# Nineteen bf16 products into an unread PSUM bank taken out of the router stage of a two-block transformer kernel

## The chip, the cores and the metric

The kernel runs on one core of a Trainium2 chip. The time is device microseconds from launch to end; three runs of the kernel before were timed, and one more execution was recorded by the hardware profiler. The core has five engines that work side by side and signal each other with semaphores: PE (TensorE, matrix products, with a weight load ahead of each), DVE (VectorE), ACT (ScalarE), POOL (GpSimd) and SP, which only issues transfers here.

## The reference

The input is one sequence of 256 tokens by 1024 features. Three layers are computed: sparse attention with a squared-ReLU MLP, gated linear attention with a second MLP, and a last layer that mixes a gated delta rule with a spatial gating unit, followed by a mixture of experts. Only the way from that mixer to the experts matters here:

```
h = layer_norm_2(DEEPNORM_ALPHA * h + mix, ln1_g, ln1_b)
group_logits  = t @ router_group_w + router_group_b          # 4 groups, top 1
expert_logits = t @ router_expert_w + router_expert_b        # 16 experts, top 2 in the group
...
h = silu(einsum("td,edf->tef", t, expert_w_gate)) * einsum("td,edf->tef", t, expert_w_up)
y = einsum("tef,efd->td", h * combine, expert_w_down)
```

## The kernel before, in words

Each engine has its own program, written by hand in the order in which it runs; nothing is scheduled by a planner. An engine stops at a wait_ge until a semaphore has reached a number. PE writes to the eight banks of PSUM: `claim` waits until the bank's earlier user has read it out, `close` lets the last product of a bank signal that the bank is full.

The weights come in pieces of 1 MB through a ring. ACT rounds a piece to its high half (`w_hi`), DVE subtracts to get the low half (`w_lo`), and PE multiplies high by high, high by low and low by high. A slot of the ring is loaded again once DVE has made its low half.

The stage around the change lies between the output projection of the mixer and the experts. The 256 tokens stand in two tiles of 128, called t = 0 and t = 1. In this order:

- `sums_to_router` (L842) makes the last products of the projection (L457 to L459). While PE does that for t = 1, the router of t = 0 is put in between.
- For t = 1 nothing is left to put in between, and the router's steps follow each other. DVE adds the residual to the projection's result (`res`, L1580). `routed_transposes(1)` turns `res` (L823), ACT copies it out of PSUM (L2656), `router_logits(1)` multiplies by the router's weights of 20 columns (L832), ACT copies the logits out (L2663), and `logits_by_token(1)` turns them back (L839).
- DVE finds the group of each token (L2124 to L2129, `in_group`). PE counts with eight-column and four-column products how many tokens go before each (L1469 to L1477, bank `rank`). From these DVE works out the first group (L2169, for which SP waits before it issues the loads of the experts' weights) and the place of each token; it writes the places as a matrix of zeros and ones (`placed`, L2178, shown as tile `expert`).
- `gathered` (L867) multiplies the rows by that matrix, high halves (`r_hi`, shown as `o_hi`) and low halves (`r_lo`, shown as `o_lo`, made by DVE at L2119), in 32 products of 256 columns. ACT and DVE copy the result out (L2680, L2185), and ACT then rounds the first expert weights (L2686). After that the products of the experts start (L448, L453).

`kept_busy(n)` (L1455) issues n products of a bf16 identity with a 0/1 mask, 512 columns wide, into bank 5. They wait for nothing, signal nothing, and nothing reads bank 5 before it is written anew. There are five calls, with 3, 2, 1, 4 and 9 products.

Of the kernel before, what the change touches and what calls it, by code (L numbers as in the profile page):

```python
# [12 lines left out]
P = 128  # L13
# [27 lines left out]
def build(nc, A, out):  # L41
# [3 lines left out]
    with ExitStack() as ctx:  # L45
        def sb(name, shape, dt=F32):
            return ctx.enter_context(nc.sbuf_tensor(name, shape, dt))
# [3 lines left out]
        def S(name):  # L51
            if name not in sems:
                sems[name] = ctx.enter_context(nc.semaphore(name))
            return sems[name]


        PS = ctx.enter_context(nc.psum_tensor("PS", [P, 8, BANK], F32))
# [11 lines left out]
        identb = sb("identb", [P, P], BF16)  # L69
        maskb = sb("maskb", [P, P], BF16)  # L70
# [261 lines left out]
        def out_bank(t, half):  # L332
            return ((6, 7), (0, 2))[t][half]

        index = {name: n for n, (name, _) in enumerate(chunks)}

        split = [name for name, _ in chunks if name != "cmp_w1"]
# [38 lines left out]
        def claim(pe, name, bank):  # L376
            n = used[bank]
            used[bank] += 1
            use[name] = bank, n
            if n:  # L380
                pe.wait_ge(S(f"evac{bank}"), n)
            return PS[:, bank, :]

        def close(ins, name, chunk=None):
            bank, n = use[name]
            ins.then_inc(S(f"full{bank}"), 1)
            pieces_for[name] = reached[0]
            filled_by[name] = len(filled)
            if chunk is not None:
                release[chunk] = f"full{bank}", n + 1  # L390
# [23 lines left out]
        def _(pe):  # L414
            passed = [0]
            mm = nc.tensor.matmul
# [398 lines left out]
            def routed_transposes(t):  # L815

                for half in range(2):
                    read_out(pe, ("m4", t, half))
                for b in range(2):
                    ps = claim(pe, ("rT", t, b), 4 + 2 * t + b)  # L820
                    for i in range(4):
                        k = 4 * b + i
                        ins = nc.tensor.transpose(ps[:, i * P:(i + 1) * P], by_k(res[:, t])[:, k, :], ident[:])  # L823
                    close(ins, ("rT", t, b))

            def router_logits(t):

                ps = claim(pe, ("lT", t), 0)[0:20, 0:P]
                for b in range(2):
                    read_out(pe, ("rT", t, b))  # L830
                    for k in range(4 * b, 4 * b + 4):
                        ins = mm(ps, w_rt[:, k, :], e_xT[:, k, t * P:(t + 1) * P], start=k == 0, stop=k == KT - 1)  # L832
                close(ins, ("lT", t))

            def logits_by_token(t):

                read_out(pe, ("lT", t))
                ps = claim(pe, ("rl", t), 1)
                close(nc.tensor.transpose(ps[:, 0:20], e_lT, ident[0:20, 0:20]), ("rl", t))  # L839

            def sums_to_router():

                n = [None] * 4
                for i in (1, 2, 3):
                    pe.wait_ge(S("o_split"), TT + 2 + 4 + 4 + 1 + i)
                    n[i] = take(("sout", i))
                    for half in range(2):
                        ins = row_products(n[i], 2 * i, 0, half, False, i == 3)
                        if i == 3:
                            close(ins, ("m4", 0, half))  # L850
                for half in range(2):
                    for i in (1, 2, 3):
                        if (half, i) == (0, 3):
                            routed_transposes(0)
                        elif (half, i) == (1, 2):
                            router_logits(0)
                        elif (half, i) == (1, 3):
                            logits_by_token(0)
                        ins = row_products(n[i], 2 * i, 1, half, False, i == 3)
                        if half and i < 3:  # L860
                            spent(ins, ("sout", i))
                    close(ins, ("m4", 1, half), ("sout", 3) if half else None)
# [244 lines left out]
            for t in range(TT):  # L1107
                claim(pe, ("o", t), t)
                for g in range(2):
                    for i in range(4):  # L1110
                        mm(PS[:, t, i * P:(i + 1) * P], a_vc2[:, i, 64 * g:64 * g + P], a_pcT[:, g, t, :],
                           start=(g + i == 0), stop=False, skip_group_check=True)
# [93 lines left out]
            for h in range(4):  # L1206
                ps = claim(pe, ("go", h), nxt())
                for e in range(2):
                    for t in range(TT):
                        ins = mm(ps[:, e * T + t * P:e * T + (t + 1) * P], c_v[:, t, h * T + e * P:h * T + (e + 1) * P], c_at[:, t, h, :],  # L1210
                                 start=(t == 0), stop=(t == 0), skip_group_check=True)
# [240 lines left out]
            ps = claim(pe, "rc", 4)  # L1452
            ins = mm(ps[:, 0:40], ones[:], w_rc[:].rearrange("p a n -> p (a n)"), start=True, stop=True)
            close(ins, "rc")
            def kept_busy(n):  # L1455

                for _ in range(n):
                    mm(PS[:, 5, :].rearrange("p (a b) -> p a b", a=4), identb[:], maskb[:].unsqueeze(1).broadcast_to([P, 4, P]), start=True, stop=True)

            sums_to_router()  # L1460
            kept_busy(3)
            routed_transposes(1)
            kept_busy(2)
            router_logits(1)
            kept_busy(1)
            logits_by_token(1)
            kept_busy(4)
            ps = claim(pe, "rank", 4)
            mm(ps[:, 0:12].rearrange("p (a g) -> p a g", a=3)[:, 0:2], onesb[:], start_of[:].unsqueeze(1).broadcast_to([P, TT, GROUPS]),  # L1469
               start=True, stop=False, skip_group_check=True)  # L1470
# [5 lines left out]
            for o, last in ((4, trib), (8, onesb)):  # L1476
                ins = mm(ps[:, o:o + 4], last[:], in_group[:, 1], start=False, stop=True, skip_group_check=True)  # L1477
            close(ins, "rank")
            kept_busy(9)
            pe.wait_ge(S("placed"), 1)  # L1480
            pe.wait_ge(S("r_hi"), TT)
            for j in range(4):
# [1391 lines left out]
        def _(sp):  # L2874
# [60 lines left out]
            for n, (name, parts) in enumerate(chunks):  # L2935
# [9 lines left out]
                if n == 0:  # L2945
                    (_, src, _), = parts
                    for h, name in enumerate(("first_weights", "weights0")):
                        dst = ring[:, 0, h * PIECE // 2:(h + 1) * PIECE // 2].rearrange("p (k n) -> p k n", n=W)
                        sp.dma_start(dst, src[:, h * KT // 2:(h + 1) * KT // 2, :]).then_inc(S(name), 16)
                    continue  # L2950
                if name[0] in ("gu", "ed"):
                    if first_group is None:
                        sp.wait_ge(S("first_known"), 1)
                        first_group = sp.value_load(first[0:1, 0:1], min_val=0, max_val=GROUPS - 1)
                    for what, (e, k0), (kn, _) in parts:
                        load_expert(what, e, k0, kn, ring_at(n), first_group)
                    continue
# [38 lines left out]
```

## Time and profile before

| | us |
|---|---|
| three runs | 1170.41, 1170.54, 1172.81 |
| median | 1170.54 |
| profiled execution, its own time | 1170.01 |
| span of the profiled execution | 1168.3 |
| mean granted clock of TensorE | 0.999 of full |
| PE busy | 1145.7 (98%) |
| DVE busy | 819.4 (70%) |
| ACT busy | 625.9 (54%) |

The span goes from the first instruction to the last; 1.7 us of the profiled time lie around it. The durations of products overlap, because they are pipelined: a product of 512 columns is recorded with 0.38 us, and the next one starts 0.22 us after it. So the distance between starts tells how fast PE streams. The granted clock is given as a share of 2.4 GHz, 0.5 being the lower level of 1.2 GHz.

### The profile page before, as it was taken

How to read it: one execution, taken by the hardware profiler on the slowest of the kernel's cores; microseconds unless marked ns; L12 is line 12 of the kernel's file. 1: busy time of each engine (PE TensorE's matmuls, PEld its weight loads, DVE VectorE, ACT ScalarE, POOL GpSimd, SP SyncE). 2: the span in 40 equal slices, each digit the busy share in tenths (PEclk: the TensorE clock that was granted, in tenths of full speed). 3: DMA queues.
4: the chain of work that ended last, by engine and by line, in shares of the span. 5: the costliest groups of instructions: out<-in, count | busy, mean ns of one | idle time of the engine just before them, and what ended most of it. 6: DMA issues, size and time to landing. Idle time of an engine off the chain costs nothing.

```text
span 1168.3 us, 16603 instructions
## 1 busy us (share of the span) xinstructions
PE 1145.7 (98%) x6669; PEld 994.5 (85%) x6669; DVE 819.4 (70%) x1042; ACT 625.9 (54%) x782; POOL 154.1 (13%) x137
## 2 busy tenths in 40 slices
PE   8999999999999999999999999999999999999997
PEld 8988888888889888888889999889988768888775
DVE  6467876666964788666697953597267677568987
ACT  5474633433565454434456744774476326457763
POOL 8600310000410022000032040003110000000000
PEclk9999999999999999999999999999999999999999
DMA  9824565655465446655534331443156308669990
GB/s 267 192 72 144 163 229 186 198 187 192 124 202 181 135 153 221 213 180 182 195 118 167 134 108 56 156 150 123 59 176 218 129 10 279 217 217 331 360 351 36
DMA packets 138477, 204.74 MB, mean 175 GB/s; under 512 B 14131, under 2 KB 97810, under 8 KB 138402
## 3 DMA queue, kind: packets, MB, share of 16 engines
q1 hardware_dynamic: 136178, 195.79, 51.4%
q0 software_dynamic: 2224, 7.90, 2.0%
q8 instruction: 53, 0.87, 0.3%
q14 instruction: 22, 0.18, 0.1%
HBM read 202.63 MB, written 1.05 MB: 174 GB/s over the span
## 4 chain that ended last, share of the span: by engine, by line
PE 80%; DVE 8%; DMA 4%; ACT 3%; SPq 3%; issue 1%; DVEq 0%; ACTq 0%
PE PS L448 20%; PE PS L453 14%; PE PS L676 11%; PE PS L488 9%; PE PS L646 8%; DVE w_lo L1553 3%; PE PS L1334 2%; ACT w_hi L2277 2%; DMA ring<-in_expert_w_up 2%; PE PS L592 2%; SPq L2964 2%; PE PS L1347 2%; DVE st L1582 1%; PE PS L1259 1%; DVE res L1580 1%; DMA ring<-in_a_w_in 1%
## 5 line engine op out<-in xcount | busy, mean ns | idle before, releaser
L1553 DVE TENSOR_TENSOR w_lo<-ring,w_hi 128x2048 fp32r<-128x2048 f32 x170 | 402.0, 2372 | 132.4 <-ACT w_hi L2277 130.1
L2277 ACT ACTIVATE w_hi<-ring 128x2048 fp32r<-128x2048 f32 x169 | 322.9, 1914 | 167.3 <-PE PS L453 108.5
L448 PE MATMUL PS<-w_hi,o_hi 128*128 128x512 f32 x340 | 133.3, 392 | 1.5 <-DVE o_lo L1821 1.1
L448 PE MATMUL PS<-w_hi,o_lo 128*128 128x512 f32 x340 | 132.8, 390 | 0.0
L2289 ACT ACTIVATE AR<-PS 128x512 f32<-128x512 f32 x100 | 55.7, 597 | 94.9 <-PE PS L1334 38.1
L488 PE MATMUL PS<-x_both,w_hi 128*128 128x512 f32 x448 | 106.1, 389 | 0.0
L488 PEld LDWEIGHTS PS<-x_both,w_hi 128*128 128x128 f32 x448 | 84.1, 188 | 17.5
L453 PE MATMUL PS<-w_lo,o_hi 128*128 128x512 f32 x340 | 85.6, 389 | 0.0
L453 PE MATMUL PS<-x_both,w_lo 128*128 128x256 f32 x656 | 85.4, 283 | 0.2 <-DVE w_lo L1691 0.2
L453 PEld LDWEIGHTS PS<-x_both,w_lo 128*128 128x128 f32 x656 | 83.4, 191 | 2.5 <-DVE w_lo L1691 0.4
L676 PE MATMUL PS<-w_hi,x_both 128*128 128x512 f32 x320 | 84.5, 400 | 0.2 <-DVE x_both L2080 0.2
L448 PEld LDWEIGHTS PS<-w_hi,o_hi 128*128 128x128 f32 x340 | 63.9, 188 | 15.6 <-DVE o_lo L1821 1.5
L2830 POOL TENSOR_TENSOR xt<-res,gb 128x1024 f32<-128x1024 f32 x8 | 31.3, 3914 | 340.8 <-DVE o_lo L1821 185.8
L453 PEld LDWEIGHTS PS<-w_lo,o_hi 128*128 128x128 f32 x340 | 63.8, 188 | 13.3
L448 PEld LDWEIGHTS PS<-w_hi,o_lo 128*128 128x128 f32 x340 | 64.0, 188 | 12.4
L646 PE MATMUL PS<-x_both,w_hi 128*128 128x256 f32 x512 | 70.5, 288 | 0.0
L2428 ACT ACTIVATE AR<-PS 128x256 f32<-128x256 f32 x56 | 21.5, 385 | 88.0 <-PE PS L453 88.0
L676 PEld LDWEIGHTS PS<-w_hi,x_both 128*128 128x128 f32 x320 | 57.9, 188 | 11.3 <-issue 0.9
L646 PEld LDWEIGHTS PS<-x_both,w_hi 128*128 128x128 f32 x512 | 64.5, 192 | 2.8 <-issue 2.7
L2022 DVE TENSOR_TENSOR AR<-AR,PS 128x512 f32<-128x512 f32 x24 | 16.5, 688 | 47.6 <-PE PS L1347 35.9
L448 PE MATMUL PS<-w_hi,expert 128*128 128x512 f32 x192 | 49.6, 400 | 0.0
L448 PE MATMUL PS<-x_both,w_hi 128*128 128x256 f32 x384 | 48.7, 285 | 0.0
(504 smaller groups left out, 1993.3 us busy)
## 6 DMA issues: line engine op xcount, KB each, us to landing
ring<-in_mlp_w SPq DMA_DIRECT2D x64, 1024.0 KB, 5.4
ring<-in_w_in SPq DMA_DIRECT2D x32, 1024.0 KB, 6.6
ring<-in_c_w_in SPq DMA_DIRECT2D x12, 1024.0 KB, 5.3
ring<-in_expert_w_gate SPq DMA_DIRECT2D x24, 512.0 KB, 5.0
ring<-in_expert_w_up SPq DMA_DIRECT2D x24, 512.0 KB, 6.3
ring<-in_expert_w_down SPq DMA_DIRECT2D x11, 1024.0 KB, 7.2
ring_e<-in_expert_w_down SPq DMA_DIRECT2D x5, 1024.0 KB, 7.2
ring<-in_a_w_in SPq DMA_DIRECT2D x4, 1024.0 KB, 8.5
```

The costliest lines, as they stand in the source:

```text
L448: mm(out, a, b, start=first and i == 0, stop=False, skip_group_check=True)
L453: return mm(out, a, b, start=False, stop=last, skip_group_check=True)
L488: mm(ps, wh[:, k, m * P:(m + 1) * P], x_both[:, :, k, :], start=k == 0, stop=False, skip_group_check=True)
L592: ins = mm(ps[t], x_[:, KT // 2 * b + k, t * P:(t + 1) * P], w[:, k, :], start=first and k == 0, stop=last and k == KT // 2 - 1, skip_grou ...
L646: ins = mm(ps[j][:, o], (wl if low else wh)[:, k, c], x_[:, KT // 2 * half + k, :], start=(half, low, m, k, h) == (0, 0, 0, 0, 0), stop=(h ...
L676: ins = mm(ps[j], a_[:, KT // 2 * half + k, c], (wl if low else wh)[:, k, :], start=(half, low, k, h) == (0, 0, 0, 0), stop=half == 1 and ...
L1334: ins = mm(ps[:, h * P:(h + 1) * P], s_Bl[:, t, h, :], s_Ti[:, t, h, :], start=True, stop=True)
L1347: ins = mm(ps[:, h * P:(h + 1) * P], s_R[:, t, h, :], s_Y[:, t, h, :], start=True, stop=True)
L1553: v.tensor_tensor(w_lo[:, m % PARTS], ring_at(index[split[m]]), w_hi[:, m % PARTS].bitcast(F32), ALU.subtract)\
L2277: a(w_hi[:, m % PARTS], ring_at(index[split[m]]), ACT.Copy).then_inc(S("hi_split"), 1)
L2289: evacuated(a(out, ps if in_ is None else in_(ps), func, scale=scale), name)
L2830: after(gp.tensor_tensor(xt[:, t, :], res[:, t, :], gb[:, 0, :], ALU.mult))
```

## The change

The helper `kept_busy` and its five calls are taken out. Nothing else is edited; below this place the line numbers are lower by 10.

```
             close(ins, "rc")
-            def kept_busy(n):
-
-                for _ in range(n):
-                    mm(PS[:, 5, :].rearrange("p (a b) -> p a b", a=4), identb[:], maskb[:].unsqueeze(1).broadcast_to([P, 4, P]), start=True, stop=True)
-
             sums_to_router()
-            kept_busy(3)
             routed_transposes(1)
-            kept_busy(2)
             router_logits(1)
-            kept_busy(1)
             logits_by_token(1)
-            kept_busy(4)
             ps = claim(pe, "rank", 4)
...
             close(ins, "rank")
-            kept_busy(9)
             pe.wait_ge(S("placed"), 1)
```

On PE, from the last product of the projection to the first of the gathering, the program of the changed kernel against that of before reads as follows. L1458 is the product in `kept_busy`, L823, L832 and L839 are the router's steps of t = 1, L1469 to L1477 the counting.

```order
 L459 MATMUL PS<-w_hi,o_lo 128x512
-L1458 MATMUL PS<-maskb,identb 128x512 x3
 L823 MATMUL PS<-ident,res 128x128 x8
-L1458 MATMUL PS<-maskb,identb 128x512 x2
 L832 MATMUL PS<-AR,w_rt 20x128 x8
-L1458 MATMUL PS<-maskb,identb 128x512
 L839 MATMUL PS<-ident,AR 128x20
-L1458 MATMUL PS<-maskb,identb 128x512 x4
```

The other 13 products stood around the counting; of the changed kernel alone, the same place reads:

```order
1499 L839 MATMUL PS<-ident,AR 128x20
1500 L1460 MATMUL PS<-start_of,onesb 128x8
1501 L1463 MATMUL PS<-in_group,trib 128x4
1502 L1465 MATMUL PS<-in_group,onesb 128x4 x2
1503 L1468 MATMUL PS<-in_group,trib 128x4
1504 L1468 MATMUL PS<-in_group,onesb 128x4
1505 L867 MATMUL PS<-expert 128x256
1506 L867 MATMUL PS<-expert,o_hi 128x256
```

The order of all that is left is as before; on DVE, ACT, POOL and SP no instruction moves.

## Rows read from the trace of the kernel before

**Rows 1.** The page's head and its row of the granted clock in 40 slices.
```profile
span 1168.3 us, 16603 instructions
...
PEclk9999999999999999999999999999999999999999
```

**Rows 2.** Chain that ended last, router of t = 1: start us, us, what.
```profile
953.75 0.66 PE PS L1458 x3
...
955.71 0.43 PE PS L1458 x2
956.15 1.88 PE PS L832 x16
958.02 0.32 PE PS L1458
...
962.22 1.14 DVE o_lo L2119
...
966.51 0.60 ACT x_both L2680
```

**Rows 3.** One line's instructions, L1458: duration ns min/median/max, first and last start us.
```profile
L1458 PE MATMUL PS<-maskb,identb x19: 377/379/390, 953.6 to 961.6; 128*128 128x512 bf16 x19
```

**Rows 4.** Timeline 953 to 969: start us, us, engine, line, what [idle before <-releaser].
```profile
953.86 0.69 DVE L1580 SCALAR_TENSOR_TENSOR res<-xt,PS 128x512 f32<-128x512 f32 x1 [0.51 <-PE PS L459]
...
954.65 1.06 PE L823 MATMUL PS<-ident,res 128*128 128x128 f32 x8 [0.24 <-issue]
...
955.37 0.60 ACT L2656 ACTIVATE AR<-PS 128x512 f32<-128x512 f32 x1 [4.66 <-PE PS L823]
...
956.12 1.91 PE L832 MATMUL PS<-AR,w_rt 128*20 128x128 f32 x16
...
958.06 0.27 ACT L2663 ACTIVATE AR<-PS 20x128 f32<-20x128 f32 x1 [1.42 <-PE PS L832]
...
958.38 0.23 PE L839 MATMUL PS<-ident,AR 20*128 20x20 f32 x1
...
959.57 0.23 DVE L2129 TENSOR_SCALAR in_group<-AR 128x4 bf16<-128x4 f32 x1
...
959.85 0.18 PE L1477 MATMUL PS<-in_group,trib 128*128 128x4 bf16 x1 [0.19 <-DVE in_group L2129]
...
959.91 2.10 PE L1458 MATMUL PS<-maskb,identb 128*128 128x512 bf16 x9
...
961.60 0.61 DVE L2178 TENSOR_SCALAR expert<-slot_no,AR 128x256 fp32r<-128x256 f32 x2
...
962.27 0.39 PE L867 MATMUL PS<-expert 128*128 128x256 f32 x1 [0.25 <-DVE expert L2178]
...
968.10 4.04 PE L448 MATMUL PS<-w_hi,x_both 128*128 128x512 f32 x16 [1.17 <-ACT w_hi L2686]
```

**Rows 5.** One line's instructions each, the transposes at the kernel's start and in the router.
```profile
L1004 PE MATMUL PS<-ident,xt x16: 272/421/444, 4.6 to 7.8; 128*128 128x128 f32 x16
...
L823 PE MATMUL PS<-ident,res x16: 270/272/299, 944.8 to 955.4; 128*128 128x128 f32 x16
```

**Rows 6.** Timeline, the last products of the kernel.
```profile
1160.16 0.62 PE L988 MATMUL PS<-expert 128*128 128x512 f32 x2
```

**Rows 7.** Busy time by stretch: from:to us, length, engines (instructions), granted clock, DMA share, GB/s.
```profile
1161.40:1164.80 3.40, 0.00 (x0) 0.00 (x0) 3.26 (x7) 0.29 (x1) 0.00 (x0) 1.00 0.04 13
1164.80:1168.30 3.50, 0.00 (x0) 0.00 (x0) 0.96 (x2) 0.00 (x0) 0.00 (x0) 0.51 0.40 150
...
963.40:966.90 3.50, 3.50 (x28) 3.33 (x28) 2.69 (x5) 1.83 (x4) 0.00 (x0) 1.00 0.95 291
...
1050.00:1100.00 50.00, 50.00 (x224) 40.37 (x223) 45.02 (x33) 38.71 (x34) 0.00 (x0) 1.00 0.99 342
```

**Rows 8.** Waits of PE between 969 and 1155 us: us in total, times, longest.
```profile
PE PS L448 <- ACT expert L2720: 0.6, 1, 0.6
PE PS L448 <- ACT w_hi L2277: 0.4, 1, 0.4
```

## Prediction

> **What bounds the kernel now.** I read the page first: the span is 1168.3 us and the granted clock is full in each of the 40 slices [rows 1]. Then the chain of waits in the router's stretch [rows 2], the timeline of the same stretch [rows 4], the line of the removed products [rows 3], and last the two places at which the clock is not full, the kernel's start and its end [rows 5 to 7]. The reader is to see in the timeline that from 953.6 to 962.3 us PE is not the engine that sets the pace. DVE and ACT hand one small step to the next, and PE answers. The 19 products fill what is left: they start between 953.6 and 961.6 [rows 3]. The chain charges six of them to the path, with 0.66, 0.43 and 0.32 us, 1.41 in all [rows 2]. That charge has to be tested place by place, because a chain that goes back along an engine names whatever stood there last.
>
> **The change part by part.** Each removed product streams for about 0.22 us. Nine of them, with the 0.38 us of the last, take 2.10 [rows 3, 4], so eight distances are 1.72 and one is 0.215; 19 are 4.1 us of PE's time. What is behind each group, and what that would have waited for anyway:
>
> - Three before the transposes L823. These start at 954.65; DVE's `res`, which they read, ends at 953.86 + 0.69 = 954.55. The step of 0.1 us is a semaphore and a weight load. Gain 0.
> - Two before the logits L832. These start at 956.12. Their first operand is ACT's copy, which ends at 955.37 + 0.60 = 955.97. With the same 0.1 they could start at 956.06. Gain up to 0.06 us, and it is on the path, since the rest of the router follows.
> - One before L839, which starts at 958.38, 0.05 after ACT's copy of the logits ends (958.06 + 0.27 = 958.33). Gain 0.
> - Four before the counting. The counting products that close the bank wait for `in_group` of t = 1, which ends at 959.57 + 0.23 = 959.80, and start at 959.85. Gain 0.
> - Nine before the gathering. It starts at 962.27; the matrix it reads is ready at 961.60 + 0.61 = 962.21. The nine are through at 959.91 + 2.10 = 962.01. Gain 0.
>
> All these are [rows 4]. So as work the products cost 0.06 us, between 0 and the 1.41 us that the chain charges; I take 0.06, since five pairs of rows say the same.
>
> What they cover is the other part. Take them out, and PE has between the end of L832 (956.12 + 1.91 = 958.03) and the gathering (962.27) only the transpose L839, of 20 columns, and six counting products of eight or four columns [rows 4]: 4.24 us with next to no work. What such a stretch does to the clock, the trace shows once. The last product of the kernel ends at 1160.16 + 0.62 = 1160.78 [rows 6]. PE then does nothing, the clock reads 1.00 until 1164.8, and 0.51 in what follows, which is the lower level, 1.2 GHz [rows 7]. So 4.0 us of idleness behind busy work was enough once. In the new kernel the quiet stretch is 4.24 us, as long as that, though with seven tiny instructions in it, and ahead of it PE is less busy than it is at the end. I therefore take a fall as likelier than not, near 962 to 963.5 us.
>
> The price of a low clock is seen at the start. The 16 transposes L1004 come after 4.6 us of idleness; they start from 4.6 to 7.8, 0.213 us apart, with a median of 421 ns and one, the fastest, of 272. The same shape in the router, L823, has a median of 272 ns [rows 5], and its eight instructions in 1.06 us are (1.06 - 0.27) / 7 = 0.113 apart [rows 4]. The low clock doubles the distance, and it lasted about 3.1 us of steady products before it went up. (The profile's clock reads full there; the distances tell otherwise.)
>
> The page "TensorE: Matmul & The Clock Gate" of the Trainium skill (Part 4: PE-mode transpose) says that transposes do not count as activity for the clock as other products do. Here the rows disagree: the clock went up behind 15 transposes and nothing else [rows 5]. If the page were right, the eight of L823 would not hold the clock either, and it could fall before L832, which is the long fall priced as a rival below.
>
> Now the loss. The first four gathering products have room: DVE's low half ends at 962.22 + 1.14 = 963.36 [rows 2], and four products at the low clock, from 962.27, take 0.46 us more than their 0.46 and are through before it. From 963.4 on 28 products fill 3.5 us [rows 7], and ACT's copy (966.51) and the experts' first product (968.10, after 1.17 us of idleness) hang on them [rows 2, 4]. If the clock is low for 3.1 us from 963.4, PE does 1.55 us of work in that time, and the loss is 1.55 us. If it fell at 962.1, most of a microsecond of the low stretch lies before 963.4, and the loss is 0.9. If it falls only at 964, all of it hits work again. I take 1.5 us. Bounds: 0 (no fall) below, and above the whole block at half speed, 28 x 0.12 = 3.3 us, with a part of L448.
>
> Does the loss reach the end? Behind 968 PE waits for others only 1.0 us in all until 1155 [rows 8]; it is itself what frees the ring, so a late PE makes late transfers. Nothing there takes the loss up, except perhaps the 0.4 us in front of one L448 wait for weights.
>
> Sum against the profiled execution: 1170.01 - 0.06 + 1.5 = 1171.45. The median of the runs is 0.53 above that execution, so the forecast is 1172.0 us, 0.12% above the median of before.
>
> **The rivals.**
>
> No fall: the seven small instructions count as work, or the stretch isn't quiet for long enough. For it: there is no gap without an instruction above 2.4 us (959.9 to 962.3), where the end of the kernel has 4.0. Against it: there is hardly any work in them. Time 1170.54 - 0.06 = 1170.5. The same time comes out where the loss is taken up later: transfers run at a share of 0.99 from 1050 to 1100 [rows 7], and if they and not PE set the pace there, a delay ahead of them vanishes. Against that, PE is busy for 50.00 of these 50 us.
>
> The long fall, the one on the slower side. The router's matrix work from 953.4 on is thin too: transposes and products with 20 columns of weights [rows 4]. If that is too little to hold the clock, it falls between 956 and 958, doubles a part of the 1.88 us of L832 (up to +1.9), and comes back only after the gathering has run wholly at half speed (+3.3). Half of the first and all of the second is +4.2, so 1174.7. The same class holds a fall near 963 from which the clock needs twice the 3.1 us to rise: the block at half speed, +3.3, so 1173.8. It is slower by over 0.2% once the clock is low for more than 4.7 us of work on the path.
>
> The products do cost what the chain charges: 1.41 us are won and the clock stays, 1169.1. Against it stand the five pairs of rows. Bank 5 is written by them while others are read; no row shows a step slowed by that.
>
> **How the numbers follow.** One short fall 0.45 (1171.4 to 1172.6), no fall or a loss taken up 0.30 (1170.2 to 1170.8), a long fall 0.20 (1172.9 to 1175.5), a gain of the chain's charge 0.05. The boundary of 0.2%, about what a measurement of this kernel tells from no change, is 2.34 us: 1168.2 and 1172.9. The long fall lies above it, with a little of the short one: 0.21 slower. Hardly anything lies below: 0.02 faster. The rest, 0.77, is the same. The range goes from 1170.1, which takes in the case without a fall, to 1174.2, which cuts off about half of the long falls. What the fall costs can differ from run to run, since its moment needn't be the same in each.
>
> **What would show it.** In the profile of the changed kernel: a mean granted clock below 0.999, and a clock near 0.5 in a stretch that begins between 961 and 965; the gathering products 0.23 apart instead of 0.12, and L448 starting 1 to 1.7 us later against L832's end. Up to 962.3 each step of router, copies and counting should stand within 0.1 us of where it was. A granted clock that stays full would show the first rival; one that falls before L832 is done, the long fall. Wrong altogether would be a router stage that is shorter by a microsecond or more.

## The result and the profile after

Without the nineteen products the kernel takes 1173.12 us (median of 12 runs, 1171.89 to 1175.52), against 1171.07 us (12 runs, 1170.07 to 1172.81) of the kernel before on the same chip: a ratio of 1.0019, 95% interval 1.0011 to 1.0026. It is slower by about 2 us. The forecast was 1172.0 and a loss of 1.5. The profiled execution took 1171.89 us, its span is 1170.2 and its mean granted clock 0.997. Its span is 1.9 us longer than that of before: 0.58 us arise ahead of the edit, 0.99 in the stage around it and 0.34 behind it. So one profile shows what the stage lost, and the medians show what the kernel lost.

The router's timeline of the changed kernel answers to [rows 4]. Columns are start us, us, engine, line, what, and in brackets the idle time before it. Lines are lower by 10 than before, for all that stands behind the edit.

```profile
954.44 0.69 DVE L1570 SCALAR_TENSOR_TENSOR res<-xt,PS 128x512 f32<-128x512 f32 x1 [0.51 <-PE PS L459]
...
955.23 1.06 PE L823 MATMUL PS<-ident,res 128*128 128x128 f32 x8 [0.90 <-issue]
...
956.70 1.91 PE L832 MATMUL PS<-AR,w_rt 128*20 128x128 f32 x16 [0.40 <-ACT AR L2646]
...
958.96 0.23 PE L839 MATMUL PS<-ident,AR 20*128 20x20 f32 x1 [0.36 <-ACT AR L2653]
...
960.43 0.18 PE L1468 MATMUL PS<-in_group,trib 128*128 128x4 bf16 x1 [1.05 <-DVE in_group L2119]
...
962.18 0.62 DVE L2168 TENSOR_SCALAR expert<-slot_no,AR 128x256 fp32r<-128x256 f32 x2
...
962.85 0.58 PE L867 MATMUL PS<-expert 128*128 128x256 f32 x1 [2.21 <-DVE expert L2168]
...
969.67 4.00 PE L448 MATMUL PS<-w_hi,x_both 128*128 128x512 f32 x16 [1.17 <-ACT w_hi L2676]
```

This execution reaches the transposes L823 at 955.23, that of before at 954.65 [rows 4]. Those 0.58 us come from ahead of the edit and are no effect of it. From there, distances are what counts. L823 to L832 is 1.47 us in both, L832 to the gathering 6.15 (before 962.27 - 956.12 = 6.15). So no step of the router is earlier or later within its stretch. From the first gathering product to the experts' first product it was 968.10 - 962.27 = 5.83 us; now it is 969.67 - 962.85 = 6.82. The whole loss of the stage, 0.99 us, lies in the gathering.

The busy time by stretch of the same execution says why. Columns are those of [rows 7]; the figure that matters stands behind the five engines, the granted clock.

```profile
959.00:962.00 3.00, 0.58 (x7) 0.37 (x7) 2.45 (x18) 1.06 (x1) 0.00 (x0) 1.00 0.00 0
962.00:965.00 3.00, 2.15 (x8) 1.94 (x9) 2.56 (x6) 0.60 (x1) 0.00 (x0) 0.62 0.50 158
965.00:968.00 3.00, 3.00 (x23) 3.00 (x23) 1.78 (x3) 1.20 (x2) 0.00 (x0) 0.81 0.87 236
968.00:971.00 3.00, 1.83 (x10) 1.27 (x9) 1.40 (x3) 2.91 (x4) 0.00 (x0) 1.00 1.09 366
```

A mean of 0.62 over 3 us, of levels 1.0 and 0.5, is 2.28 us at the low one; 0.81 is 1.14 us. They lie together: the clock was low from 962.72 to 966.14, and the products show it. From 964.36 they start 0.21 us apart, and from 966.24 on 0.12:

```profile
965.65 0.41 PE L867 MATMUL PS<-expert,o_hi 128*128 128x256 f32 x1
...
965.86 0.41 PE L867 MATMUL PS<-expert 128*128 128x256 f32 x1
...
966.36 0.28 PE L867 MATMUL PS<-expert,o_lo 128*128 128x256 f32 x1
...
966.48 0.28 PE L867 MATMUL PS<-expert 128*128 128x256 f32 x1
```

The chain of waits after has ACT's copies and idle time ("issue") where [rows 2] had the removed line. Columns: start us, us, what.

```profile
954.33 0.90 issue
955.23 0.64 PE PS L823 x4
...
955.95 0.61 ACT AR L2646
...
958.64 0.28 ACT AR L2653
...
962.85 5.20 PE PS L867 x28
968.07 0.60 ACT x_both L2670
```

Behind the gathering PE waits as before, 0.6 us for the hidden rows of an expert and 0.8 instead of 0.4 for one piece of weights (waits of PE from 969 us on, answering to [rows 8]):

```profile
PE PS L448 <- ACT w_hi L2267: 0.8, 1, 0.8
PE PS L448 <- ACT expert L2710: 0.6, 1, 0.6
```

### The profile page after: what moved, and what is told of

Read it like the earlier page. It is cut to its first block, busy times and chain, and to the rows that moved or that the text cites. A ratio compares the mean times of both kernels' runs of the same rounds, so it can differ in the third digit from the quotient of the medians.

```text
span 1170.2 us, 16565 instructions
## 1 busy us (share of the span) xinstructions
PE 1143.7 (98%) x6650; PEld 995.4 (85%) x6650; DVE 819.6 (70%) x1042; ACT 625.2 (53%) x782; POOL 155.0 (13%) x137
## 4 chain that ended last, share of the span: by engine, by line
PE 79%; DVE 9%; DMA 4%; SPq 3%; ACT 3%; issue 1%; DVEq 0%; ACTq 0%
PE PS L448 19%; PE PS L453 14%; PE PS L676 10%; PE PS L488 9%; PE PS L646 8%; DVE w_lo L1543 3%; ACT w_hi L2267 2%; PE PS L1334 2%; PE PS L592 2%; PE PS L1347 2%; SPq L2954 1%; DMA ring<-in_expert_w_up 1%; DMA ring_e<-in_expert_w_up 1%; DVE st L1572 1%; PE PS L1259 1%
## 5 line engine op out<-in xcount | busy, mean ns | idle before, releaser
L448 PE MATMUL PS<-w_hi,o_hi 128*128 128x512 f32 x340 | 133.3, 392 | 1.9 <-DVE o_lo L1811 1.1
L448 PE MATMUL PS<-w_hi,o_lo 128*128 128x512 f32 x340 | 132.8, 391 | 0.0
L448 PEld LDWEIGHTS PS<-w_hi,o_hi 128*128 128x128 f32 x340 | 63.9, 188 | 15.9 <-DVE o_lo L1811 1.5
L448 PEld LDWEIGHTS PS<-w_hi,o_lo 128*128 128x128 f32 x340 | 64.0, 188 | 12.6
L448 PE MATMUL PS<-w_hi,expert 128*128 128x512 f32 x192 | 49.6, 400 | 0.0
L448 PE MATMUL PS<-x_both,w_hi 128*128 128x256 f32 x384 | 48.7, 285 | 0.0
```

The costliest lines, as they stand in the source:

```text
L448: mm(out, a, b, start=first and i == 0, stop=False, skip_group_check=True)
```

## The experiments

The theory: the products cost nothing as work and keep TensorE's clock up; without them it falls in the quiet stretch between the logits and the gathering, and the gathering pays. The rivals: that any of the nineteen is enough or that the thin work ahead of the logits matters as much; that an instruction now and then is enough; that it isn't the clock but a shifted load or copy.

**e1: the last two groups alone.** Thirteen products remain, those between the logits and the gathering.

```
             sums_to_router()
-            kept_busy(3)
             routed_transposes(1)
-            kept_busy(2)
             router_logits(1)
-            kept_busy(1)
             logits_by_token(1)
             kept_busy(4)
```

> Of the five groups the last two (4 and 9 products) stay, the first three (3, 2, 1) go. Theory (the change costs 2 us because the clock falls in the quiet stretch between the logits' products and the gathering): the thirteen stand in that stretch, so the clock stays full and the 28 gathering products stay 0.12 us apart. Time within 0.3 us of before, at best 0.06 below it; mean clock 0.999. Rival A (any of the nineteen counts, since the router's own thin work ahead of them is what lets the clock fall): the clock falls before the logits' products or in them, time 1 to 3 us above before. Rival B (the difference isn't the clock but the moved timing of loads and copies around the router): between before and the changed kernel, 0.6 to 1.4 us above before, whatever the clock.

Measured: 1172.08 us (11 runs), ratio 1.0008, interval 0.9999 to 1.0017. The profile has the clock at 1.00 throughout the stage, and the gathering as in before:

```profile
959.00:962.00 3.00, 2.81 (x18) 1.41 (x19) 2.45 (x18) 1.06 (x1) 0.00 (x0) 1.00 0.00 0
962.00:965.00 3.00, 2.35 (x15) 1.64 (x14) 2.80 (x7) 0.60 (x1) 0.00 (x0) 1.00 0.47 159
...
956.71 1.91 PE L832 MATMUL PS<-AR,w_rt 128*20 128x128 f32 x16 [0.40 <-ACT AR L2653]
...
962.87 0.39 PE L867 MATMUL PS<-expert 128*128 128x256 f32 x1 [0.25 <-DVE expert L2175]
```

The logits to the gathering is 6.16 us, with the first six products or without them. In the profile the mechanism came out as the theory had it. The median, 1.3 us above before, was higher than it allowed, so the same kernel was timed again (e6).

**e2: the first three groups alone.**

```
             logits_by_token(1)
-            kept_busy(4)
             ps = claim(pe, "rank", 4)
...
             close(ins, "rank")
-            kept_busy(9)
             pe.wait_ge(S("placed"), 1)
```

> The first three groups (3, 2, 1) stay, the last two (4 and 9) go. Theory: PE's stretch between the logits and the gathering is as quiet as in the changed kernel, so the clock falls there: gathering products 0.21 us apart for part of the block, time 1.5 to 2.5 us above before, like the changed kernel. Rival A (the thin work ahead counts as much): the fall is avoided or halved, 0 to 1 us above before. Rival B: half of the difference, about 1 us above before.

Measured: 1173.43 us (11 runs), ratio 1.0020, interval 1.0010 to 1.0029, like the changed kernel. In the profile the clock is low in all of the gathering but its last five products, where the changed kernel's first profile had more than half of them at the full clock. Its stretches, and half of the block's products (min/median/max ns, first and last start):

```profile
962.00:965.00 3.00, 2.79 (x11) 2.58 (x12) 2.34 (x5) 0.60 (x1) 0.00 (x0) 0.50 0.72 208
965.00:968.00 3.00, 3.00 (x16) 3.00 (x16) 0.99 (x2) 1.20 (x2) 0.00 (x0) 0.50 0.94 259
968.00:971.00 3.00, 1.84 (x11) 1.55 (x11) 1.38 (x2) 2.28 (x3) 0.00 (x0) 0.94 1.07 370
...
L867 PE MATMUL PS<-expert x16: 279/415/582, 962.2 to 968.8; 128*128 128x256 f32 x16
```

Ten of the 11 runs have a mean clock of 0.995 to 0.997. One, the fastest (1171.79 us), has 0.998 and may have had no fall. So six products ahead of the stretch do not keep the clock up. Whether that is because of their place or because they are only six, this run does not tell; no run put six products into the quiet stretch or nine ahead of it.

**e3: nineteen products of 8 columns.**

```
-                    mm(PS[:, 5, :].rearrange("p (a b) -> p a b", a=4), identb[:], maskb[:].unsqueeze(1).broadcast_to([P, 4, P]), start=True, stop=True)
+                    mm(PS[:, 5, 0:8], identb[:], maskb[:, 0:8], start=True, stop=True)
```

> All nineteen products stay where they are, as instructions with their weight loads, but each streams 8 columns instead of 512. Theory (what keeps the clock is work in the array): it falls as without them, 1.5 to 2.5 us above before. Rival (an instruction now and then is enough to keep it): the clock stays full, time within 0.3 us of before.

Measured: 1172.35 us (11 runs), ratio 1.0013, interval 1.0004 to 1.0022, and a mean clock of 0.995 or 0.997 in each of the 11 runs. All nineteen instructions are there, and the clock falls:

```profile
L1458 PE MATMUL PS<-maskb,identb x19: 166/166/180, 953.6 to 960.1; 128*128 128x8 bf16 x19
...
962.00:965.00 3.00, 2.71 (x11) 2.51 (x12) 2.35 (x5) 0.60 (x1) 0.00 (x0) 0.50 0.71 218
```

So nineteen instructions with their weight loads are not enough; with the same number, places and order, 512 columns kept the clock up and 8 did not. The rival is out.

**e4: the changed kernel again**, with no edit.

> The changed kernel once more, for a second profile. Theory (one fall, whose moment differs from execution to execution): ratio to before 1.001 to 1.0026 again, and a low stretch of the granted clock that begins anywhere between 958 and 965 us, not necessarily at 962.7 as in the first profile; the gathering block is lengthened by half of the part of the low stretch that falls on it. Rival (the fall is tied to an instruction of the program): it begins at the same place of the program within 0.2 us, as in the first profile, 0.2 us ahead of the first gathering product.

Measured: 1172.49 us (11 runs), ratio 1.0015, interval 1.0006 to 1.0024. In this profile the low stretch is another one. It begins at 961.24 (0.55 over 2.4 us is 2.16 us at the low level) and holds to 968.06:

```profile
956.00:961.00 5.00, 2.53 (x23) 1.94 (x23) 4.52 (x19) 2.05 (x5) 0.00 (x0) 1.00 0.00 0
961.00:963.40 2.40, 1.04 (x4) 0.93 (x4) 2.26 (x8) 0.00 (x0) 0.00 (x0) 0.55 0.12 40
963.40:968.00 4.60, 4.60 (x22) 4.51 (x22) 2.08 (x5) 1.79 (x3) 0.00 (x0) 0.50 0.92 295
968.00:971.00 3.00, 1.83 (x12) 1.54 (x12) 1.39 (x2) 2.35 (x3) 0.00 (x0) 0.99 1.05 358
...
970.25 4.00 PE L448 MATMUL PS<-w_hi,x_both 128*128 128x512 f32 x16 [1.17 <-ACT w_hi L2676]
```

The fall comes 1.1 us ahead of the first gathering product (962.36) here, 0.13 ahead of it in the first profile. So it isn't tied to an instruction, and its price differs: 970.25 - 962.36 = 7.89 us to the experts against 5.83, a loss of 2.06 instead of 0.99.

**e5: the kernel before against itself.**

> The kernel before, unchanged, timed against itself. Theory: ratio 1.0000 with an interval of 0.001 to either side, mean clock 0.998 to 0.999 in every run. It shows how far two series of one kernel lie apart, by which the 1.3 us of the kernel with thirteen products is to be judged. Rival (its median was truly 1.3 us above before): then this control lies within 0.3 us and the thirteen products above 1 us once more.

Measured: 1170.91 us (11 runs) against 1170.94 (35 runs), ratio 1.0002, interval 0.9993 to 1.0011. Two series of one kernel are told apart from about 1 us on, by this interval; e1 and e6, one kernel as well, lie 1.3 and 0.1 us above their before.

**e6: the last two groups alone, again**, the kernel of e1.

> The last two groups (4 and 9) alone, timed again. Its profile had the router stage and the gathering as long as before, its median was 1.3 us above before with an interval that holds 0. Theory (the rest is spread between executions): ratio within 0.0005 of 1, clock 0.998 or 0.999 in nearly all runs. Rival (the clock falls in some executions because of the quiet pieces ahead of the logits, 954.0 to 955.2): clock 0.997 or less in a third of the runs or more, and median 0.5 to 1.5 us above before.

Measured: 1171.07 us (12 runs) against 1170.94, ratio 1.0004, interval 0.9994 to 1.0014. The 1.3 us of e1 did not come back. But the theory isn't quite whole. Of the 23 runs of e1 and e6 three have a mean clock of 0.997, with 1173.36, 1173.93 and 1174.02 us; the other 20 have 0.998 or 0.999. Of the 79 runs of the kernel before in these comparisons two have 0.997 (1172.14 and 1174.69). A run's mean clock holds the low stretch at the kernel's end too [rows 7]. In the ten profiles that stretch is 2.5 to 5.2 us long, which by itself gives 0.998 or 0.999, so 0.997 points to a fall. The first six products may then save a fall now and then. Three of 23 against two of 79 is too little to say more, and no such run was profiled.

**e7: the last nine alone** (3, 2, 1 and 4 taken out).

```
             sums_to_router()
-            kept_busy(3)
             routed_transposes(1)
-            kept_busy(2)
             router_logits(1)
-            kept_busy(1)
             logits_by_token(1)
-            kept_busy(4)
             ps = claim(pe, "rank", 4)
```

> Only the nine products right ahead of the gathering stay. Between the logits' products (end at 958.0) and the nine (start at 959.9) PE has then only the transpose of 20 columns and four small counting products. Theory (what counts is work between the logits and the gathering): the clock stays full in most runs, median 0 to 0.7 us above before. Rival (quiet from 958.0 to 959.9, with thin work ahead of it, is enough): the clock falls there as in the changed kernel, 1.5 to 2.5 us above before.

Measured: 1171.94 us (11 runs), ratio 1.0005, interval 0.9997 to 1.0014, a clock of 0.998 or 0.999 in all 11 runs. The nine alone keep it. The profiled execution has a router stage as short as before, and still a span of 1171.4 us. From the experts' first product to PE's last it took 2.6 us longer than before, and 1.4 us of that stand in front of one piece of weights late in the experts, where the executions of before and e5 waited 0.4. The last line shows that wait, the two ahead of it the clock:

```profile
959.00:962.00 3.00, 1.94 (x14) 1.03 (x15) 2.46 (x17) 1.06 (x1) 0.00 (x0) 1.00 0.00 0
962.00:965.00 3.00, 2.35 (x15) 1.62 (x14) 2.79 (x7) 0.60 (x1) 0.00 (x0) 1.00 0.48 160
...
1128.20 0.47 PE L448 MATMUL PS<-w_hi,o_hi 128*128 128x512 f32 x1 [1.76 <-ACT w_hi L2273]
```

So executions of these kernels differ by a microsecond or two with no fall of the clock, in part at this wait. What makes it longer or shorter was not looked into.

**e8: each group doubled** (6, 4, 2, 8, 18).

```
...
-            kept_busy(9)
+            kept_busy(18)
...
```

> Each group doubled (6, 4, 2, 8 and 18 products). It shows whether and how far the products lie beside other work. Theory, with 0.216 us for each and the gaps of the timeline of before: transposes 0.3 us later, logits 0.4, the transpose of the logits 0.1, counting 0.5, and the gathering 1.5 us later by the last eighteen: 2.8 us above before, clock full. Rival A (more cover than the gaps show, since PE takes weight loads ahead): under 1 us. Rival B (even the nineteen are partly on the path, as the chain of waits charges 1.4 us): 4.1 us, all of the added stream.

Measured: 1172.55 us (11 runs), ratio 1.0012, interval 1.0003 to 1.0022, with a full clock. Its timeline, PE:

```profile
957.01 1.92 PE L832 MATMUL PS<-AR,w_rt 128*20 128x128 f32 x16
...
961.46 4.04 PE L1458 MATMUL PS<-maskb,identb 128*128 128x512 bf16 x18
...
965.15 0.47 PE L867 MATMUL PS<-expert 128*128 128x256 f32 x1
...
965.69 0.28 PE L867 MATMUL PS<-expert,o_hi 128*128 128x256 f32 x1
965.80 0.28 PE L867 MATMUL PS<-expert 128*128 128x256 f32 x1
...
970.40 4.03 PE L448 MATMUL PS<-w_hi,x_both 128*128 128x512 f32 x16 [1.17 <-ACT w_hi L2686]
```

Nineteen more products, 4.1 us of stream, make the stage 1.77 us longer (L823 at 955.18, L448 at 970.40: 15.22 us against 13.45). Counted from L823 the logits are 0.36 us later and the gathering 2.35. L823 itself is 0.25 us later behind the projection's last product, which makes 2.6 against the 2.8 expected. But DVE's low half is ready by then, so the wait between the fourth and the fifth gathering product (0.39 us in before) is gone: their starts lie 0.12 us apart and not 0.67 (962.73 to 963.40). That gives half a microsecond back, which the expectation had left out; the median is 1.6 us above before. Here the products do cost: the cover ends where the gaps do.

No version here beats the kernel before.

## Why the prediction was right, point by point

The stages side by side, in us, from the starts in each profile: L823 of t = 1 to the experts' first L448, and the 28 gathering products that stand behind the low half (first to last start).

| kernel | L823 to L448 | logits to gathering | 28 products | L448 to PE's last product |
|---|---|---|---|---|
| before | 13.45 | 6.16 | 3.25 | 192.29 |
| before again (e5) | 13.45 | 6.15 | 3.25 | 192.15 |
| last 13 (e1 / e6) | 13.45 / 13.45 | 6.15 / 6.15 | 3.25 / 3.25 | 192.72 / 193.39 |
| last 9 (e7) | 13.46 | 6.16 | 3.26 | 194.85 |
| changed | 14.44 | 6.15 | 4.25 | 192.63 |
| changed again (e4) | 15.51 | 6.16 | 5.31 | 193.10 |
| 19 of 8 columns (e3) | 15.55 | 6.16 | 5.35 | 192.55 |
| first 6 (e2) | 15.72 | 6.15 | 5.53 | 192.86 |

- **The products as work.** Forecast: a gain of 0.06 us, four groups free. Right, and the 0.06 was none: L823 to L832 is 1.465 us in before (954.651 to 956.116) and 1.465 in the changed kernel (955.231 to 956.696). In both, L832 starts 0.15 us after the end of ACT's first copy (955.97 to 956.12, and 956.55 to 956.70); the forecast had taken 0.1 for that step. The 1.41 us that the chain charged were worth nothing. The two products in front of L832 reached up to its start (955.71 + 0.43 = 956.14 in [rows 2]), so the chain found no idle time there and went back along PE.
- **The fall of the clock.** Forecast as likelier than not, from the 4.0 us at the kernel's end. It came in both profiles, and the mean clock was 0.995 to 0.997 in all 23 runs of the changed kernel. So the chance of 0.45 + 0.20 was low. The seven small instructions did not prevent it, nor did the nineteen more of e3. The evidence for it was thin, though: one stretch of 4.0 us at the kernel's end. Over the ten profiles the clock falls between 2.3 and 5.0 us after the kernel's last product. In e5, the kernel before again, that product ends at 1160.9 and the clock is low from 1163.4; in e6 it ends at 1161.7 and 0.70 over 4.2 us puts the fall at 1166.7 (columns as in [rows 7]):

```profile
1161.40:1163.40 2.00, 0.00 (x0) 0.00 (x0) 1.90 (x4) 0.29 (x1) 0.00 (x0) 1.00 0.13 47
1163.40:1168.40 5.00, 0.00 (x0) 0.00 (x0) 2.46 (x5) 0.00 (x0) 0.00 (x0) 0.50 0.28 105
...
1165.00:1169.20 4.20, 0.00 (x0) 0.00 (x0) 1.64 (x4) 0.00 (x0) 0.00 (x0) 0.70 0.34 125
```

- **Its length and place.** This step was undersized in length and oversized in price. The forecast took 3.1 us at the low level, from the kernel's start [rows 5], half of it lost, and so 1.5. The first profile has 3.4 us, of which 1.26 us pass ahead of the 28 products, and loses 0.99; that is nearly the forecast's own case of an early fall (0.9). The second has 6.8 us, over all of the 28 products but the last seven, and loses 2.06; e2 and e3 lose 2.27 and 2.10. Once the block runs, a product takes 0.213 us instead of 0.117, so 0.45 of the low time that falls on the 28 products is lost, and not half. This gives every loss: 2.16 us of low time on them in the first profile make 0.97, 4.57 in the second 2.06, 5.01 in e2 2.25. The whole block at the low clock, which the forecast priced at 3.3 us, did not occur.
- **One execution for a duration.** The 3.1 us came from a single start of the kernel. In the changed kernel's first profile all of the 16 transposes L1004 are slow, and eight products behind them still take 2.08 us, up to 10.3 us, where in before five of that kind take 0.86. So the clock was low for about 5.6 us there:

```profile
L1004 PE MATMUL PS<-ident,xt x16: 421/421/447, 4.7 to 7.9; 128*128 128x128 f32 x16
...
8.21 2.08 PE L512 MATMUL PS<-x_both,w_hi 128*128 128x256 f32 x8
```

- **The number.** The time is 2.05 us above before in the first series and 1.72 in the second. Of the 23 runs nine have a mean clock of 0.997, like the profile with 3.4 us, ten have 0.995, like the profiles with 6.8 us, and four 0.996. So the long stretch, to which the forecast gave 0.20 as a rival (a clock that needs twice as long to rise), is about as common as the short one, and the median of 1173.12 lies where the forecast had put that rival (1172.9 to 1175.5). That 1172.0 is near is partly luck: the low time was taken too short for about half of the executions and its price a little too high.
- **Low time ahead of the work is free.** e4's clock was low for 1.1 us ahead of the gathering, while DVE worked. The first four gathering products were slow in both profiles, and still the fifth started 1.13 us after the first, as in before, since it waits for DVE's low half. The mean clock of a run is a weak guide to its time: the nine runs at 0.997 have a median of 1172.38 us and the ten at 0.995 one of 1172.86, but the changed kernel's 1175.23 us came at 0.997 and 1172.20 at 0.995. The forecast's first sign, a mean clock below 0.999 in the profile, is weak too: e1, e5, e7 and e8 read 0.998 with no fall in the stage.
- **Whether it reaches the end.** Right: the last column of the table has no trace of a loss taken up. It moves by a microsecond or more (192.15 to 194.85) in kernels with a full clock too, in part by the late wait for weights.
- **Transposes as activity.** The Trainium skill ("TensorE: Matmul & The Clock Gate", Part 4: PE-mode transpose) says that transposes do not count as PE-busy in the same way. The clock's rise behind transposes alone [rows 5] speaks against that; of the ten profiles it stands in two, before and e1, and in the others products of L512 had run as well before the rise. The forecast had the clock perhaps fall before L832 by the page. In no profile did it: L832's median stays at 272 ns or 273. This tests the page little: with the transposes left out PE lacks products for 2.4 us there (954.33 to 956.70 in the changed kernel), and at the kernel's end, where PE does nothing, the clock fell within 2.5 us in only two of the ten profiles.
- **The rivals.** No fall: out, by 23 runs. The chain's charge: out. A fall before the logits are done: did not occur. A low stretch of twice the length: it came in one of two profiles, at 2.06 us and not 3.3. A shifted load or copy instead of the clock: out within the stage, where only the spacing of the gathering products changed and it changed with the clock. What the changed kernel loses outside the stage lies within the scatter of single profiles and was not resolved.

What stays open is what sets the moment of a fall and whether it lasts 3.4 or 6.8 us, and how the rare falls in e1, e6 and before come about.

## What to carry to other kernels

Empty products in the waits of the tensor engine cost nothing as long as each group ends before the thing that PE waits for: the stage took 13.45 or 13.46 us with 19, 13 or 9 of them. They are worth it where PE would otherwise have next to nothing to stream, as in the 4.2 us here, with a dense block behind. The last nine of the 19 did the whole work in 11 runs, and the first six alone did not in at least ten of 11; the middle four alone, or fewer than nine, were not tried. A chain of waits that names such products has proved nothing: compare when each group ends with when its successor's operand is ready. And judge a change near the clock's price by distances within the stage in several profiles, since one profile had half the loss of another. The same holds for a forecast: a duration of the low clock read from one place of one profile can be off by a factor of two.

## What the runs showed of the hardware

- Eleven executions with nineteen instructions of 8 columns each, with their weight loads, had the clock fall like those with none (mean clock 0.995 or 0.997; low from 961.2 to 968.06 us in the profile of e3). Nineteen such instructions do not hold it.
- After a fall the clock was low for 3.4 us in one profile of the changed kernel and for 6.8 in the other, in e2 and in e3; in the longer one the first 1.1 us went by with PE nearly idle.
- The clock falls at other moments in other executions. In the changed kernel it fell 0.1 us ahead of the first gathering product in one profile and 1.1 in the other; at the kernel's end it fell from 2.3 to 5.0 us after the last product over the ten profiles.
- In the gathering, a product of 256 columns costs 0.213 us at 1.2 GHz and 0.117 at 2.4 GHz, a ratio of 1.83 and not 2.
